# Half of the re-layout transfers ahead of a 31-tap convolution, issued on ScalarE's queue in place of SyncE's

**Trace summary.** One profiled execution on the slowest core, in us unless ns is written; L12 is line 12 of the kernel. 1 busy time (PEld: TensorE's weight loads), 2 busy tenths in 40 slices (PEclk: granted clock), 3 DMA queues, 4 the chain that ended last, 5 costly groups with the idle time before them and its releaser, 6 DMA issues.

```text
span 1860.2 us, 26182 instructions; the slowest of 8 cores (1855.8 to 1860.2 us)
## 1 busy us (share of the span) xinstructions
PE 1824.9 (98%) x9574; PEld 947.6 (51%) x9574; DVE 637.7 (34%) x979; ACT 351.9 (19%) x610; POOL 535.2 (29%) x564
## 2 busy tenths in 40 slices
PE   7999999999999999999999999999999999999997
PEld 5788656544444444444444444444444444444566
DVE  4422355522222222135213321322232132224786
ACT  4523002211111113320000000000000000026555
POOL 1487512112211224432221122112102211237333
PEclk9999999999999999999999999999999999999999
DMA  8754544523444349776245333533533453430513
GB/s 202 149 98 79 88 74 94 94 69 68 78 84 89 68 76 197 147 126 118 52 86 96 64 73 68 100 60 68 102 69 57 88 93 50 87 69 12 92 69 114
DMA packets 60397, 165.81 MB, mean 89 GB/s; under 512 B 8944, under 2 KB 23408, under 8 KB 60272
## 3 DMA queue, kind: packets, MB, share of 16 engines
q0 software_dynamic: 36720, 133.71, 41.7%
q1 hardware_dynamic: 23552, 30.42, 5.5%
HBM read 285.14 MB, written 8.39 MB: 158 GB/s over the span
## 4 chain that ended last, share of the span: by engine, by line
PE 94%; DMA 2%; DVE 1%; SPq 1%; issue 1%; ACT 0%; POOL 0%; POOLq 0%; DVEq 0%; ACTq 0%
PE bank L400 64%; PE bank L623 16%; PE bank L604 6%; PE bank L676 5%; PE bank L437 2%; DMA big<-x_ph 2%; SPq L1424 1%; DMA big<-wflat 1%; DVE big L1349 0%; SPq L1413 0%; DVE big L1134 0%; DVE bank L1340 0%; DVE bank L1354 0%; ACT big L1077 0%; DVE big L1138 0%
## 5 line engine op out<-in xcount | busy, mean ns | idle before, releaser
L400 PE MATMUL bank<-big 128*128 128x512 bf16 (+4 forms) x6292 | 1240.9, 357 | 4.0 <-DVE big L1256 1.2
L400 PEld LDWEIGHTS bank<-big 128*128 128x128 bf16 x6292 | 618.3, 98 | 602.5 <-issue 6.4
L623 PE MATMUL bank<-big 128*128 128x512 bf16 x1408 | 318.2, 379 | 1.3 <-DVE big L1306 1.3
L733 POOL DMA_DIRECT2D big<-wflat x253 | 139.6, 558 | 366.7 <-PE bank L400 305.5
L842 POOL TENSOR_TENSOR big<-big 128x512 f32<-128x512 f32 x88 | 111.2, 1264 | 446.7 <-ACT big L1045 446.7
L623 PEld LDWEIGHTS bank<-big 128*128 128x128 bf16 x1408 | 137.7, 98 | 167.6 <-issue 1.7
L1045 ACT ACTIVATE big<-big 128x512 f32<-128x512 f32 x88 | 55.4, 630 | 785.7 <-DVE big L1319 785.6
L1331 DVE TENSOR_TENSOR big<-big,bank 128x512 f32<-128x512 f32 x192 | 132.0, 688 | 169.1 <-PE bank L400 168.9
L1322 DVE TENSOR_TENSOR big<-bank,big 128x512 bf16<-128x512 f32 x88 | 60.9, 692 | 242.9 <-PE bank L400 232.3
L1319 DVE TENSOR_TENSOR big<-bank,big 128x512 f32<-128x512 f32 x88 | 60.8, 691 | 233.3 <-PE bank L623 233.1
L676 PE MATMUL bank<-big 128*128 128x384 bf16 (+1 forms) x768 | 119.0, 308 | 1.2 <-DVE big L1331 1.2
(11 more groups left out here) (117 smaller groups left out, 809.7 us busy)
## 6 DMA issues: line engine op xcount, KB each, us to landing
big<-wflat POOLq DMA_DIRECT2D x254, 512.0 KB, 7.5
big<-x_ph SPq DMA_DIRECT2D x16, 528.0 KB, 13.8
big<-x_res SPq DMA_DIRECT2D x16, 512.0 KB, 5.3
out<-big SPq DMA_DIRECT2D x8, 768.0 KB, 3.7
big<-big SPq DMA_DIRECT2D x128, 16.5 KB, 3.7
big<-big SPq DMA_DIRECT2D x128, 16.0 KB, 3.0
out<-big SPq DMA_DIRECT2D x2, 512.0 KB, 3.2
out<-big SPq DMA_DIRECT2D x4, 256.0 KB, 3.5
```

The costliest lines, as they stand in the source:

```text
L400: r = e.matmul(out, lhsT=l, rhs=rh, start=(i == 0), stop=(i == n - 1))
L623: r = e.matmul(bank[tt][:, :], lhsT=w[:, kc, :], rhs=hg(kc)[:, half[tt]], start=(kc == 0), stop=(kc == 15))
L733: e.dma_start(out=slots[SLOT_OF[i]], in_=w_d[:, i * SLOT:(i + 1) * SLOT]).then_inc(d_w[SLOT_OF[i]], 16)
```

**Old kernel.**

- median of 3 runs: 1862.65 us (1862.15 to 1863.97)
- the profiled execution's own time: 1861.68 us
- its span, slowest core: 1860.2 us (cores 1855.8 to 1860.2)
- granted TensorE clock, all cores: 0.996
- busy over the span: PE / DVE / ACT / POOL: 98% / 34% / 19% / 29%
- chain that ended last, by engine: PE 94%, DMA 2%, DVE 1%, SyncE's queue 1%, issue 1%

**Task.**

```python
n = rmsnorm(h, g_mix[i])
proj = jnp.einsum("bsd,dc->bsc", n, w_in[i])          # 2048 -> 9216 columns
a_h, a_b, a_c, glu_v, glu_g, gate_a, gate_b = jnp.split(proj, cuts, axis=-1)
...                                                    # mixer A: 3-tap gated convolution, gives y_a
bv, bg = jnp.split(b_glu[i], 2)
u = (glu_v + bv) * jax.nn.sigmoid(glu_g + bg)          # 1024 channels
v = causal_depthwise_conv(u, conf_dw_w[i]) + conf_dw_b[i]   # 31 taps
v = jax.nn.silu(layernorm(v, conf_ln_g[i], conf_ln_b[i]))
y_b = jnp.einsum("bsc,cd->bsd", v, w_pw_b[i]) + b_pw_b[i]
m = jax.nn.sigmoid(gate_a) * y_a + jax.nn.sigmoid(gate_b) * y_b
h = h + jnp.einsum("bsd,de->bse", m, w_o[i])
...                                                    # SwiGLU, per-layer embeddings, final RMSNorm
```

**Patch.** Of the 16 transfers of each block, the eight of the channel groups 1 and 3 are issued on ScalarE's queue, directly behind the mask of the block; the eight of the groups 0 and 2 stay on SyncE's queue. Sources, destinations, sizes and the semaphore that the convolution waits for are as before.

```diff
@@ scalar_program, umask(j)
             e.wait_ge(gv_dve, nb(j, NP - 1) + 1)
             e.activation(out=u[:, j % 4, :, 0:HP], in_=u[:, j % 4, :, 0:HP], func=AF.Copy, scale=prm[:, P_HM:P_HM + 1]).then_inc(u_msk, 1)
+
+            e.wait_ge(u_msk, j + 1)
+            if j >= 4:
+                e.wait_ge(cv_full, 2 * (j - 3))
+            for q in range(NP):
+                for g in (1, 3):
+                    e.dma_start(out=up[32 * q:32 * q + 32, j % 4, g, :], in_=u[32 * g:32 * g + 32, j % 4, q, :]).then_inc(d_up[j % 4], 16)
@@ sync_program
             for q in range(NP):
-                for g in range(4):
+                for g in (0, 2):
                     e.dma_start(out=up[32 * q:32 * q + 32, j % 4, g, :], in_=u[32 * g:32 * g + 32, j % 4, q, :]).then_inc(d_up[j % 4], 16)
```

**Outcome.** The edit cost 1.1% of the run time.

| | before | after |
|---|---|---|
| median | 1863.31 us (1862.15 to 1865.52, 4 runs) | 1883.78 us (1881.45 to 1886.41, 4 runs) |
| ratio, 95% interval | | 1.0111 [1.0099, 1.0122] |
| profiled execution's own time, span | 1861.68, 1860.2 us | 1881.45, 1879.9 us |
| granted TensorE clock by core | 0.996 | 0.991 to 0.994 |
| PE / DVE / ACT / POOL busy, us | 1824.9 / 637.7 / 351.9 / 535.2 | 1826.1 / 636.6 / 350.8 / 535.6 |

The change costs 20.5 us, about twice the forecast, and the time lies above the range.

What follows compares the result with a forecast made beforehand. TensorE was taken to bound the kernel during the 31-tap stage, with transfers hardly holding it up. Delays of 7 us at convolution 1 and 3.2 us at block 7, about 10 us, gave 1872.5 us, range 1864 to 1881; 83% slower.

Steps and rivals of the forecast that it cites:

- the three places: Waits at the end of block 3's value matmuls, ahead of convolution 1 and ahead of convolution 6; about 10 us net.
- An issue costs ScalarE what it costs SyncE, 0.59 us: ScalarE's queue: assumed to pay SyncE's 0.59 us per issue, about 0.63 us with the gap behind it.
- the strongest counter-case, cheap issues: ScalarE's queue: an issue holds it for a small part of 0.59 us, slack hides it; about 1861.5 us, 3% faster.
- Blocks 4 to 6 stall nothing: Blocks 4 to 6: one convolution (4.1 us) and 7.4 us of gate matmuls hide 5 us of issues.
- Blocks 0 to 2 make the end of block 3's value matmuls about 4 us late: Blocks 0 to 2: sigmoids wait for 5 us of issues, VectorE holds block 3's banks; about 4 us late.
- eight issues are about 5 us: Behind each block's mask: eight issues occupy about 5 us of ScalarE's in-order queue.
- Block 3's issues ahead of the eviction of convolution 0 delay convolution 1 by another 3 us: Block 3: eight issues sit ahead of eviction 0, which convolution 1 needs; another 3 us, about 7 us late together.
- Block 7 costs 3.7 us less 0.5 us, 3.2 us in all: Block 7: issues delay eviction 5, convolution 6 starts 3.7 us late; 0.5 us returns before convolution 7; net 3.2 us.
- the sum: Whole kernel: 7 us late at convolution 1 plus 3.2 us net from block 7, about 10 us, none swallowed later.

**Why the change made the kernel slower, and why the prediction fell short.**

The main cause of the 20.5 us is ScalarE's queue, which is worked off in order. Behind the mask of each block of channels stand eight issues of about 0.61 us, ahead of work that TensorE soon needs, and hold the queue for 5.5 to 6.0 us at the places that matter on the slowest core. TensorE then waits three times, 4.1 to 4.3 us each: ahead of the last gate matmuls of block 3, and ahead of the convolutions of blocks 1 and 6 (convolutions 1 and 6). Behind each wait it runs at the lower of its two clocks. With all transfers left on SyncE and ScalarE held for 4.9 us by copies that nobody needs, the kernel took 1879.0 us, 16.9 us more than before, with waits of 2.05, 3.59 and 3.66 us at the same places. So neither the second queue nor its transfers are needed for the bulk of the loss.

How long TensorE waits follows from how long ScalarE is held. Ahead of convolutions 1 and 6 the wait is 1.3 us shorter than the held stretch in each of three kernels: 1.3 us behind 2.6 us (four issues for each block), 3.6 behind 4.9 (copies), 4.1 behind 5.5 (eight issues). Ahead of the end of block 3's value matmuls the stretches of blocks 0, 1 and 2 add up: on six of the eight cores of the changed kernel this end is late by their sum less 11.3 us (19.2 less 11.3 is 7.9 us on core 0). With four issues for each block the sum is 8.6 to 10.6 us, and the end is at most 0.3 us late. So the loss doesn't go with the number of issues: four for each block in place of eight took 1865.7 us, 3.2 us more than before and not half of 20.5.

The prediction said slower, by 10 us, and put the loss at the three places. Its points:

- *An issue costs ScalarE what it costs SyncE, 0.59 us, so that the strongest counter-case, cheap issues, fails.* Right: the median is 0.614 us. The Trainium skill, page "DMA: Bandwidth & Descriptors", section "Issuing engines are not separate DMA queues", says that issuing on several engines saves only the time on the sequencer, and that this is usually small beside the transfer. For one transfer the trace agrees: 0.61 us of issue stand against 3.9 us (median) until it lands. But eight issues in a row took 5.3 to 5.7 us at the places that matter on the slowest core, longer than one transfer's landing, and what they saved on SyncE's queue had hardly held TensorE up (before, at most 0.9 us ahead of convolution 7 and 1.3 us ahead of convolution 1).
- *Blocks 4 to 6 stall nothing.* Right for ScalarE: no wait of TensorE on it came up there. Overlooked: ScalarE's late squares delay GpSimd's weight loads. With blocks 4 to 6 alone on ScalarE the kernel took 1867.9 us, since the transfers of block 7 landed late, most likely because of these loads, and convolution 7 waited up to 3.7 us for them. In the changed kernel this stays hidden.
- *Blocks 0 to 2 make the end of block 3's value matmuls about 4 us late.* The mechanism was right, the size wrong: on the slowest core it is 6.6 us late (39.25 us behind the matmuls that sum the squares, 32.62 before). The step that failed is "eight issues are about 5 us": the three stretches took 5.96, 5.93 and 5.70 us. The sum went by the median issue, but single issues of these groups took 0.8 to 1.2 us. The trace before already had the longer time: SyncE's 16 issues of block 7 took 12.1 us there, 0.75 us each. Where copies held ScalarE for 4.94 us the end was 3.5 to 3.9 us late on seven of the eight cores, as forecast. With blocks 0 to 2 alone on ScalarE the kernel took 1870.4 us, 7.8 us more than before. The 16 gate matmuls behind this wait took 3.68 us, where they take 1.96 us at full clock, but this is mostly hidden: on seven of the eight cores TensorE waits again, 0.2 to 1.2 us, ahead of the last value matmuls.
- *Block 3's issues ahead of the eviction of convolution 0 delay convolution 1 by another 3 us.* Right: 3.0 us (9.6 us late in all, less 6.6).
- *Block 7 costs 3.7 us less 0.5 us, 3.2 us in all.* Wrong in size: from the start of convolution 1 to the end of the measured stretch the loss is 8.1 us (137.15 against 129.09 us). The wait is 4.25 us in place of 3.7, since ScalarE is held for 5.5 us. The rest is a term that the sum didn't have: convolution 1 took 6.90 in place of 4.10 us (2.8 us; 1.7 us on six of the other cores), and the matmuls behind the wait of block 7 lost about 1.5 us.

So the sum was short by two terms: longer held stretches, and TensorE's clock. The measured stretch, from the matmuls that sum the squares to those behind convolution 7, grew by 14.3 us with copies that held ScalarE for about the 5 us of the forecast, where the sum had 10.2. The 4.1 us between are about the slow matmuls of that run, on average 2.2 us in convolution 1 and 1.9 us behind the wait of block 7. From there to the changed kernel's 18.4 us it is another 4.1 us, which fits the longer stretches: 3.8 us more by the end of block 3 and about 0.5 us more at each later wait, less some slow matmuls.

That the clock slows these matmuls is shown: the granted clock is 0.50 behind each 4 us wait, and with the waits filled by spare matmuls convolution 1 took 4.10 us again on all cores. The Trainium skill, page "TensorE: Matmul & The Clock Gate", section "Part 1: The HAM clock gate (the "warmup" mystery)", gives TensorE two clocks, 1.2 GHz after idleness and 2.4 GHz when busy; the trace agrees, with 0.50 behind 4 us of idleness. Behind waits of 1.2 to 1.7 us, in the kernel with four issues for each block, it stayed at 1.00. What the clock is worth at convolution 1 is shown by two cores of the kernel with the copies, which reached it equally late behind the same wait of 3.59 us: the one at 0.50 took 6.75 us, the one that had stayed at 1.00 took 4.11 us and reached convolution 6 2.6 us sooner. What the clock is worth in the whole time was not isolated: with the waits filled the kernel took 1883.7 us, since another wait and ScalarE's held stretches grew.

By place, the slowest core lost 6.6 us through blocks 0 to 2, 3.0 us of wait and 2.8 us of slow matmuls through block 3, and 5.3 us through block 7, 17.7 us in all in the measured stretch. Block 7 alone on ScalarE cost 7.1 us, as its issues were slower in that kernel (5.5 to 7.0 us for eight, 5.1 to 5.3 us in the changed one); block 3 was not run alone. About 2 us ahead of the first changed instruction, on the slowest core, are not shown to belong to the change.

**What to carry to other kernels.**

Here the issue of a transfer took 0.6 us of the issuing engine's queue on ScalarE as on SyncE, so look at what stands behind new issues in program order and how much slack it has, not at how idle the engine is on average (ScalarE was 19% busy). At the two convolutions that waited for ScalarE the slack was 1.3 us, and what went beyond it was paid in full. For several issues in a row, take the mean of such groups in the trace, not the median issue. When a forecast has TensorE idle for some us, look up in the rows how TensorE ran behind earlier waits of that length, and add the slow matmuls to the sum: the trace before has a wait of 4.77 us at 44 us, and a mean granted clock of 0.70 from 50 to 56 us.

**What the runs showed of the hardware.**

Eight issues in a row took from 5.0 to 7.6 us on ScalarE, by place and run, though the median issue is 0.61 us: up to five of a group take more than 0.7 us, single ones up to 2.5 us. Behind waits of 2.0 to 3.7 us TensorE's granted clock fell to 0.50 on some cores and stayed at 1.00 on others. The last of block 7's transfers, 16.5 KB within SBUF, landed in 1.8 to 3.3 us where the weight loads before it had landed, and in 4.0 to 5.9 us where two of them were still under way.
